# A four-layer decoder step on eight cores: every cached page tile staged through scratch, and a shorter spacing of its gathers

**Trace summary.** One profiled execution on the slowest core, in us unless ns is written; L12 is line 12 of the kernel. 1 busy time (PEld: TensorE's weight loads), 2 busy tenths in 40 slices (PEclk: granted clock), 3 DMA queues, 4 the chain that ended last, 5 costly groups with the idle time before them and its releaser, 6 DMA issues.

```text
span 3002.2 us, 53440 instructions; the slowest of 8 cores (2947.0 to 3002.2 us)
## 1 busy us (share of the span) xinstructions
PE 2250.2 (75%) x18071; PEld 1374.4 (46%) x18071; DVE 1421.5 (47%) x3176; ACT 1290.7 (43%) x2686; POOL 554.9 (18%) x624
## 2 busy tenths in 40 slices
PE   3577888867898566667777777788956977777786
PEld 1245655445654223344444454454433554444553
DVE  1235433345434451265465666634156466666634
ACT  2234422344222332353466666632344366666632
POOL 0032245531344123302122222200000000000000
PEclk8788999988999578889999999999978999999998
DMA  6366499974699376925778888742142455555424
GB/s 166 52 127 127 84 188 198 176 138 99 125 191 189 75 173 120 199 72 112 202 207 214 234 220 217 191 78 45 29 92 71 124 188 186 183 194 182 164 46 124
DMA packets 208360, 435.44 MB, mean 145 GB/s; under 512 B 25424, under 2 KB 144472, under 8 KB 203864
## 3 DMA queue, kind: packets, MB, share of 16 engines
q0 software_dynamic: 88816, 140.12, 31.2%
q1 hardware_dynamic: 119280, 291.91, 29.6%
HBM read 459.96 MB, written 112.41 MB: 191 GB/s over the span
## 4 chain that ended last, share of the span: by engine, by line
PE 50%; DVE 17%; ACT 13%; issue 12%; DMA 6%; DVEq 0%; another core or an unknown queue 0%; POOL 0%; ACTq 0%; SPq 0%; POOLq 0%
PE psF L944 36%; ACT s_Pb L1521 5%; DVE s_st L1812 5%; PE psF L1323 4%; DVE s_hT L1581 3%; PE psF L1308 2%; PE psF L1309 2%; ACT s_PTb L1532 2%; DVE s_mP L1634 2%; DMA s_wsl<-memw 2%; PE psF L1098 1%; ACT s_mP L1424 1%; PE psF L1084 1%; DMA qn_s<-s_qst 1%; DMA v_s<-s_stg 1%
## 5 line engine op out<-in xcount | busy, mean ns | idle before, releaser
L944 PE MATMUL psF<-s_hT,s_wsl 128*128 128x412 bf16 (+1 forms) x2800 | 545.5, 357 | 87.0 <-DVE s_hT L1581 30.8
L920 POOL DMA_INDIRECT s_pgt<-cache,s_idx x444 | 427.4, 963 | 808.9 <-PE psF L944 510.5
L944 PE MATMUL psF<-s_mixT,s_wsl 128*128 128x412 bf16 (+2 forms) x2464 | 501.7, 362 | 25.8 <-DVE s_stg L1692 12.5
L1812 DVE TENSOR_REDUCE s_st<-psF 128x1 f32<-128x1024 f32 (+7 forms) x384 | 338.7, 910 | 276.9 <-PE psF L1311 123.5
L1521 ACT ACTIVATE s_Pb<-psF,s_st 128x1024 bf16<-128x1024 f32 (+7 forms) x384 | 319.7, 867 | 299.2 <-DVE s_st L1816 219.8
L944 PEld LDWEIGHTS psF<-s_hT,s_wsl 128*128 128x128 bf16 x2800 | 284.3, 103 | 333.8 <-issue 147.5
L1308 PE MATMUL psF<-s_kT,s_qnr 128*128 128x512 bf16 (+3 forms) x640 | 241.5, 377 | 169.0 <-ACT s_Pb L1521 164.0
L944 PEld LDWEIGHTS psF<-s_mixT,s_wsl 128*128 128x128 bf16 x2464 | 251.4, 104 | 235.5 <-issue 77.5
L1587 DVE SCALAR_TENSOR_TENSOR s_mixT<-s_th,psF 128x412 bf16<-128x412 f32 (+1 forms) x240 | 140.1, 584 | 351.0 <-ACT s_th L1411 313.1
L1411 ACT ACTIVATE s_th<-psF 128x412 f32<-128x412 f32 (+1 forms) x240 | 123.4, 514 | 282.9 <-PE psF L944 190.9
L1309 PE MATMUL psF<-s_kr,s_qrr 128*128 128x512 bf16 (+3 forms) x640 | 231.9, 374 | 0.0
(11 more groups left out here) (198 smaller groups left out, 2885.9 us busy)
## 6 DMA issues: line engine op xcount, KB each, us to landing
s_px<-pg_s SPq DMA_DIRECT2D x121, 576.0 KB
pg_s<-s_pgt SPq DMA_DIRECT2D x111, 576.0 KB
s_pgt<-pg_s SPq DMA_DIRECT2D x103, 576.0 KB
s_wsl<-wout POOLq DMA_DIRECT2D x16, 768.0 KB
pg_s<-s_px SPq DMA_DIRECT2D x17, 576.0 KB, 10.8
s_v<-v_s SPq DMA_DIRECT2D x16, 516.0 KB, 10.5
s_wsl<-wm POOLq DMA_DIRECT2D x8, 1024.0 KB
s_wsl<-memw POOLq DMA_DIRECT2D x32, 256.0 KB, 5.6
```

The source lines that it names most:

```text
L920: po.indirect_dma_start(out=pg_ap(c)[:, g * ROW:(g + 1) * ROW], out_offset=None, in_=cache_d[:, :], in_offset=bass.IndirectOffsetOnAxis(id ...
L944: ins = pe.matmul(out, a, b, start=(first and i == 0), stop=(final and i == len(pairs) - 1))
L1812: dve.tensor_reduce(out=st[:, o:o + 1], in_=psF[:, p0:p0 + 2, :].rearrange("p a b -> p (a b)")[:, 0:n], axis=AX.X, op=ALU.max, negate=True ...
```

**Timings so far.**

| what | value |
|---|---|
| time, median of 3 runs | 3005.39 us |
| time of the profiled execution | 3003.23 us |
| its span on the slowest core (core 3) | 3002.2 us |
| spans of the 8 cores | 2947.0 to 3002.2 us |
| PE / DVE / ACT / POOL busy | 75% / 47% / 43% / 18% |
| queue 0 (GpSimd's DMAs: gathers and weights) | 140.12 MB, 31.2% of 16 engines |
| queue 1 (SyncE's DMAs: stores and loads) | 291.91 MB, 29.6% of 16 engines |
| HBM read / written | 459.96 MB / 112.41 MB |

**Computes.**

```python
# 32 sample sequences, 16384 past tokens each, in pages of 128 tokens
ckv_past = cache_ckv[page_table].reshape(db, past, KV_RANK)        # KV_RANK = 256
krope_past = cache_krope[page_table].reshape(db, past, QK_ROPE)    # QK_ROPE = 64
...
for l in range(DEPTH):                                             # DEPTH = 4
    if l == N_A_LAYERS:                                            # 2
        ckv_new, krope_new = shared_latent_kv(x, pos, g_kv_in, w_kv_down, g_kv_latent)
        ckv_all = jnp.concatenate([ckv_past, ckv_new], axis=1)
        krope_all = jnp.concatenate([krope_past, krope_new], axis=1)
    h = rmsnorm(x, g_norm[l])
    if l < N_A_LAYERS:
        ...                                                        # pooling branch
    else:
        tok = mla_mix(c_q, pos, ckv_all, krope_all, g_q_latent[j], w_q_up[j], w_k_up, w_v_up)
    mem_o = mem_attend(...)                                        # 256 memory tokens
    x = x + mixed @ w_out[l]
# in mla_mix:
s = (einsum('bthc,bsc->bhts', q_lat, ckv) + einsum('bthr,bsr->bhts', q_rope, krope)) * MLA_SCALE
p = jax.nn.softmax(s_masked, axis=-1)
o_lat = einsum('bhts,bsc->bthc', p, ckv)
```

**Change tried.** All 128 tiles are now gathered and stored during layers 0 to 2, and a gather is put into the list after every 15 units of cost, not 20. 384 gathers x 20 and 512 gathers x 15 are both 7680 units, so the last one has the same place in the list. In the first attention stage nothing is gathered or stored; its 128 tiles are loaded from scratch, as in the second.

```diff
-PIECE = 20
+PIECE = 15
 
 def moved(i):
-    return i % 4 != 1
+    return i >= 0
 
 MOVED = [i for i in range(NTILES) if moved(i)]
...
                 add('pS', j=j, k=k, ps=ss['s'], pg=[tiles[4 * k + b] for b in range(4)])
-                if j == 0:
+                if j == 0 and not moved(4 * k + 1):
                     add('pgkeep', i=4 * k + 1, pg=tiles[4 * k + 1])
...
-        for n in ['d_pools', 'o_y'] + ENDS['sp'] + ['o_pg%d' % i for i in range(4)] + ['o_px%d' % i for i in range(5)]:
+        for n in ['d_pools', 'o_y'] + ENDS['sp'] + ['o_pg%d' % i for i in range(4)]:
             w.wait_ge(n, M.n[n])
```

**After the run.** Slower: a run takes 2.7% more time than it did.

The kernel after takes 3109.41 us as the median of 4 runs (3076.15 to 3126.7), the kernel before 3001.8 us (2994.87 to 3015.06). The ratio of the runs that compare is 1.0272 with a 95% interval of 1.0191 to 1.0353: slower by 2.7%, some 80 us (the medians over all runs are 108 us apart).

What follows compares the result with a forecast made beforehand. TensorE was taken to pace the dense products, with DMA full in the busiest stretches, and the score-maximum-exponential chain the first attention stage. 3005 - 14 + 40 = 3031, set to 3025 us as more might be absorbed; range 2984 to 3080.

Steps and rivals of the forecast that it cites:

- the denser gathers would cost more than attention gives back: Whole kernel: about 40 us added on PE's path against 14 us saved in the first attention stage.
- attention would give back 14 us: First attention stage without gathers: its row maxima would take 485.9 us, as in the second stage, instead of 500.0 us.
- about 145 us of DMA work wouldn't fit: About 450 us of busy span before attention: 78 more gathers and 20 more stores, near 145 us beyond DMA capacity.
- up to 1.4 us a gather and 2 us a store: DMA prices from the attention slices: 1.4 us per gather at most, about 2 us per tile load or store.
- the three busiest slices: 75 us slices before attention at DMA share 1.04, 1.01 and 1.02, with 44, 39 and 32 GpSimd instructions, nearly all gathers.
- a quarter to a third: Part of the 145 us reaching PE's path, about 40 us, in output products of layers 0 and 1 and layer 2's start.
- a ring of four buffers: Before attention: four ring buffers let gathers lag, helping absorb most of the near 145 us of DMA work.
- the lighter stretches drain the backlog: Before attention: less busy stretches catch up on DMA work, helping absorb most of the near 145 us.
- weight loads suffer as they stand behind gathers: Dense products before attention: weight loads share one queue behind gathers, and PE already waits for them now and then; no separate size.

**Why the prediction was wrong.**

It forecast 3025 us, between 2984 and 3080. Measured were 3109 us as the median of 4 runs against 3002, and 2.7%, some 80 us, in the ratio of the runs that compare.

The main cause of the slowdown is the shorter spacing of the gathers: it put more gathers and stores into stages where the 16 DMA engines had no room left, and the extra transfers lengthened these stages. The spacing by itself, with the 32 tiles left in the attention stage, slowed the kernel as much as the whole change (ratio 1.027). In the output products of the first two layers the engines stood at a share of 1.04 before the change; with 27 to 29% more bytes these stages took 24% longer (117.0 to 144.7 us and 115.9 to 144.1 us on core 5), 56 of the 96.8 us by which that core reached the first attention stage later.

That full DMA engines are the mechanism is shown for cores 4 to 7. Plain copies added to the kernel before, outside the queues of gathers and weights, took the first output product of core 5 from 117.0 to 169.9 us. Three quarters of the store bytes taken out of the changed kernel, every gather kept, brought it back to 120.3 us and the start of attention from 1516.5 to 1428.9 us. The Trainium skill, "DMA: Bandwidth & Descriptors", section "Issuing engines are not separate DMA queues", says that transfers from the scalar, sync and gpsimd queues all run on the same 16 engines. The copies, issued by ScalarE, agree with their 52.9 us. The share counts the time that transfers took, so it doesn't tell whether the engines or the memory behind them set the rate, and no run separates the two; nor does any run give what the bytes of the gathers cost by themselves.

For cores 0 to 3, which set the kernel's time, this mechanism is not shown to be enough. With the store bytes cut, cores 4 to 7 were back at 2957 to 2964 us, but one pair of cores 0 to 3 still held the kernel at 3081 to 3087 us (2990 before). On core 2 the first output product took 130.1 us at a share of 0.93, against 116.1 us at 1.01 before the change.

Point by point:

- That the denser gathers would cost more than attention gives back: right in sign.
- That attention would give back 14 us: right on two cores only. It gained 18 us on core 3 (500.0 to 481.6) and 12 on core 2 (496.9 to 485.4), and within 4 us nothing on the others (481.9 to 482.0 on core 5), because there the stage with gathers had hardly been longer than the one without.
- That about 145 us of DMA work wouldn't fit, at up to 1.4 us a gather and 2 us a store: of the right order. The 44, 39 and 32 GpSimd instructions that it took for nearly all gathers in the three busiest slices were 36, 33 and 26 gathers. Share times length, summed from the start to attention on core 5, rose from 1004 to 1177 us, by 173 us, over all stages.
- That "a quarter to a third", 40 us, of it would reach TensorE, since a ring of four buffers, weights loaded ahead and lighter stretches would absorb the rest: this step failed, it is the mis-sized term. In the output products the DMA time rose by 33 us each and the stage by 28, or 84%; to the start of attention it was 97 of 173 us, or 56%. The share of 1.04 already stood in the rows before. Where the engines were full, buffers moved the wait and hardly made it smaller.
- That the lighter stretches drain the backlog: only in part. Outside the two output products the DMA time rose by 106 us and the stages by 41, or 39%. Layer 0, at a mean share of 0.63 before, took 24 us more of it and grew by 4.7; layer 1, at 0.75, took 37 and grew by 16.5. The prediction had nothing on TensorE's path in these. With fewer gathers in the output products and more in the other stages, the kernel was no faster (ratio 1.0367).
- That weight loads suffer as they stand behind gathers: the wait is real (the first output product's wait for small weights went from 7.6 to 20.7 us), but moving a load did not help. With the load of the memory tokens, which another wait hangs on, issued from another queue, that wait went from 16.7 to 3.4 us, and the weights behind it took the time back, 20.8 to 40.0 us.

What the prediction had no word for is the difference between the cores. The spacing alone slowed cores 4 to 7 by somewhat over half of what the whole change does (2950 to 2987 us before, 3011 to 3030 in two runs with the spacing, 3034 to 3081 with both), but the slowest core by all of it. Cores 0 to 3 lose something more when gathers are dense. With the store bytes cut, core 2 needed 120 us more than core 5 (49 before the change), though both spent the same time on transfers (1765 and 1761 us), and TensorE shows 26 to 32 us of waits on cores 0 to 3 that the profile puts on nothing, on the others none. With all gathers reading one page as well, the kernel took 3038 to 3046 us and the waits stayed; so the addresses may play some part, which two runs of each don't show safely. What these waits are is open, and so is how the 80 us of the measured slowdown split between them and the DMA engines on the slowest core.

**What to carry to other kernels.**

Before moving transfers into a stage, read the DMA share of that stage, not of the span: where it is at 1.0, charge most of the transfer time of what is added (84% here), whatever buffers and prefetch stand in between, and at a mean of 0.6 to 0.8 over hundreds of microseconds charge a good part of it too (39% here). Take what the freed stage can give back from the core that has least of it, and look at all cores, as the slowest may be held by something that an even core doesn't show. Where a resource is full, the wait that the profile names may be only where the queue happens to end: here removing one moved it to the next load.

**What the runs showed of the hardware.**

- The mark of full DMA engines was their share, not the bytes. In the first two output products of core 5 they moved 198 to 211 GB/s at a share of 1.00 to 1.07 with gathers and whole stores, 173 and 175 GB/s at 1.06 with the stores cut to a quarter, and 190 and 186 GB/s at 1.02 and 1.01 with HBM-to-HBM copies among them. The first attention stage of that core reached 224 GB/s at 0.88.
- Cores 0 to 3 and cores 4 to 7 answer the same program differently: dense gathers left 20 to 48 us of waits without a cause in the profile on TensorE of each of cores 0 to 3, at most 1 us on cores 4 to 7. At the old spacing they were 4 to 16 us, and with plain copies added 1 to 25 us.
- 512 gathers that all read one page took the kernel with cut stores to 3038 and 3046 us, scattered pages to 3081 and 3087, on two chips and with two runs each; a difference of 40 us is near the spread of such runs.
